# Moving the residual sums, operand builds and squares of an attention output projection, and one head's transposes, to later chunks

### Which function is being tuned?

```python
# first block
hn = rmsnorm(h, mix_norm_g[i])
h = h + nsa_mixer(hn, ...)                    # attention, 16 heads in 4 groups
h = h + swiglu(rmsnorm(h, ffn_norm_g[i]), ffn_w_in[i], ffn_w_out[i])
...
# inside nsa_mixer, per head: three masked softmaxes over bias + scores,
# each weighted by a gate, then
o = (gates[:, :, 0, :, :, None] * o_c + gates[:, :, 1, :, :, None] * o_s
     + gates[:, :, 2, :, :, None] * o_w)
return o.reshape(Bsz, S, N_HEADS * DH) @ w_out
```

### Which lines change?

Four things move in the programs of ScalarE, VectorE and TensorE.

- The first output block: its sum stays in slot 14, its operand is built in slot 15 instead of right behind the sum, and its squares in slot 16 (ScalarE) instead of slot 14.
- The second output block: its sum, operand and squares, which stood between the 16th chunk's step and the 17th's, go into the steps of the third block, on ScalarE behind chunk steps 1 and 4, on VectorE behind steps 0, 1 and 5.
- The third block's operand and squares go into steps 1 and 3 (ScalarE), 1 and 5 (VectorE) of the fourth block. The fourth block's stay where they are, at the end.
- TensorE transposes the very first head's probabilities in slot 4, ahead of the scores of head 2, instead of in slot 3. The other heads' transposes stay.

```diff
@@ ScalarE
         def out_operand(n):
             for f in range(FT):
-                act.wait_ge(taken, n * 2 + B_OUT if not isinstance(n, int) or n else B_OUT + 1)
+                act.wait_ge(taken, n * 2 + B_OUT if n else B_OUT + 1)
                 operand(bass.ds(n * FT + f, 1), FFN)
+
+        def out_square(n):
             square(sq[:, :, :], h[:, bass.ds(n * FT, FT), :], n + 1).then_inc(sq_ready, 1)
 
-
-        splits(Pos(C_OUT), 2 * NB, attentions(3, ATT_SLOTS + 1) | {14: lambda: out_operand(0)})
-        out_operand(1)
-        for n in (2, 3):
-            splits(Pos(C_OUT, n, NB), NB)
-            out_operand(n)
+        splits(Pos(C_OUT), 2 * NB, attentions(3, ATT_SLOTS + 1) | {15: lambda: out_operand(0)})
+        splits(Pos(C_OUT + 2 * NB), NB, {0: lambda: out_square(0), 1: lambda: out_operand(1), 4: lambda: out_square(1)})
+        splits(Pos(C_OUT + 3 * NB), NB, {1: lambda: out_operand(2), 3: lambda: out_square(2)})
+        out_operand(3)
+        out_square(3)
@@ VectorE
             tt(h[:, kts, :], psum(B_OUT + n), h[:, kts, :], ALU.add).then_inc(taken, 1)
-            out_operands(n, B_OUT + n + 1)
...
-        splits(Pos(C_OUT), 2 * NB, heads_out(3, ATT_SLOTS + 1) | {14: first_out, 15: h_squares(0)},
+        splits(Pos(C_OUT), 2 * NB, heads_out(3, ATT_SLOTS + 1) | {14: first_out, 15: lambda: out_operands(0, B_OUT + 1)},
                softmaxes(3, ATT_SLOTS))
-        out_block(1)
-        for n in (2, 3):
+
+        for n, extras in ((2, {0: lambda: out_block(1), 1: lambda: out_operands(1, B_OUT + 2), 2: h_squares(0), 5: h_squares(1)}),
+                          (3, {1: lambda: out_operands(2, B_OUT + 4), 5: h_squares(2)})):
             unit = B_OUT + 2 * n - 2
-            splits(Pos(C_OUT, n, NB), NB, {1: h_squares(n - 1)},
+            splits(Pos(C_OUT + n * NB), NB, extras,
                    half=lambda n=n, unit=unit: add_to_h(unit, bass.ds(n * FT, HT)))
             add_to_h(unit + 1, bass.ds(n * FT + HT, HT))
-            out_operands(n, unit + 2)
+        out_operands(3, B_OUT + 6)
@@ TensorE
         def attention(gi, slot):
             n = slot // 2
             if slot % 2 == 0:
+                if n == 2 and isinstance(gi, int) and gi == 0:
+                    transposes(gi, 0)
                 if n < HPG:
                     scores(gi, n)
             else:
                 if real(gi, n - 2):
                     values(gi, n - 2)
-                if real(gi, n - 1):
+
+                if real(gi, n - 1) and not (n == 1 and isinstance(gi, int) and gi == 0):
                     transposes(gi, n - 1)
```

### What does the profiler show before the change?

One profiled execution on the slowest core, in us unless ns is written; L12 is line 12 of the kernel. 1 busy time (PEld: TensorE's weight loads), 2 busy tenths in 40 slices (PEclk: granted clock), 3 DMA queues, 4 the chain that ended last, 5 costly groups with the idle time before them and its releaser, 6 DMA issues.

```text
span 2169.9 us, 34529 instructions
## 1 busy us (share of the span) xinstructions
PE 2142.8 (99%) x12342; PEld 1886.9 (87%) x12342; DVE 1415.6 (65%) x1844; ACT 1049.6 (48%) x1373; POOL 70.1 (3%) x143
## 2 busy tenths in 40 slices
PE   9999999999999999999999999999999999999996
PEld 8888889888888888888888888888888888888885
DVE  7766665766666666645556677767777676556565
ACT  6464654544444444434444455444454454444453
POOL 1001221000000000000000000000000000000001
PEclk9999999999999999999999999999999999999998
DMA  8575433555555555555555455545555555555552
GB/s 283 189 269 183 135 108 120 185 195 182 197 178 198 189 184 193 174 204 188 190 188 180 153 168 194 183 163 188 187 181 175 174 185 187 186 188 193 186 191 97
DMA packets 108596, 395.53 MB, mean 182 GB/s; under 512 B 12306, under 2 KB 12322, under 8 KB 108512
## 3 DMA queue, kind: packets, MB, share of 16 engines
q1 hardware_dynamic: 106272, 386.97, 53.5%
q0 software_dynamic: 2096, 7.33, 1.0%
q10 hardware_dynamic: 144, 0.04, 0.0%
HBM read 389.83 MB, written 2.13 MB: 181 GB/s over the span
## 4 chain that ended last, share of the span: by engine, by line
PE 96%; DVE 2%; ACT 1%; DMA 0%; issue 0%; POOL 0%; SPq 0%; ACTq 0%
PE set L1387 52%; PE set L1395 27%; PE set L1413 4%; PE set L1419 2%; PE misc L1506 1%; PE set L1373 1%; PE set L1375 1%; PE set L1374 1%; PE misc L1578 1%; PE set L1359 1%; PE set L1361 1%; PE set L1360 1%; PE misc L1564 1%; ACT w_hl L455 1%; DMA h<-in_x 0%; PE misc L1714 0%
## 5 line engine op out<-in xcount | busy, mean ns | idle before, releaser
L729 DVE TENSOR_TENSOR w_hl<-raw,w_hl 128x1024 fp32r<-128x1024 f32 x730 | 887.6, 1225 | 571.9 <-ACT w_hl L455 565.6
L455 ACT ACTIVATE w_hl<-raw 128x1024 fp32r<-128x1024 f32 x730 | 762.2, 1055 | 785.1 <-PE set L1395 359.4
L1387 PE MATMUL set<-x_hl,w_hl 128*128 128x512 f32 x3584 | 873.9, 393 | 1.5 <-DVE t L1088 1.5
L1387 PEld LDWEIGHTS set<-x_hl,w_hl 128*128 128x128 f32 x3584 | 657.7, 189 | 129.2 <-DVE t L1088 1.9
L1395 PEld LDWEIGHTS set<-x_hl,w_hl 128*128 128x128 f32 x3584 | 462.1, 191 | 19.5 <-issue 1.4
L1395 PE MATMUL set<-x_hl,w_hl 128*128 128x256 f32 x3584 | 472.6, 284 | 0.4 <-issue 0.4
L1387 PE MATMUL set<-f_hl,w_hl 128*128 128x512 f32 x704 | 168.7, 391 | 0.0
L462 ACT ACTIVATE cross<-set 128x512 f32<-128x512 f32 (+1 forms) x150 | 87.8, 585 | 135.8 <-PE set L1387 126.4
L1387 PEld LDWEIGHTS set<-f_hl,w_hl 128*128 128x128 f32 x704 | 129.2, 188 | 24.9
L1395 PEld LDWEIGHTS set<-f_hl,w_hl 128*128 128x128 f32 x704 | 90.8, 191 | 3.7
L1413 PE MATMUL set<-w_hl,x_hl 128*128 128x512 f32 x384 | 92.9, 391 | 0.0
(11 more groups left out here) (295 smaller groups left out, 1712.7 us busy)
## 6 DMA issues: line engine op xcount, KB each, us to landing
raw<-in_weights SPq DMA_DIRECT2D x730, 512.0 KB, 4.0
bias_g<-bias POOLq DMA_DIRECT2D x4, 572.0 KB, 3.7
cur<-in_cur POOLq DMA_DIRECT2D x4, 535.0 KB, 3.7
h<-in_x SPq DMA_DIRECT2D x4, 512.0 KB, 8.5
bias<-u_dram POOLq DMA_DIRECT2D x1, 2048.0 KB, 14.0
out<-y_t SPq DMA_DIRECT2D x4, 512.0 KB, 2.7
w<-in_w POOLq DMA_DIRECT2D x1, 256.0 KB, 6.6
vm<-in_causal POOLq DMA_DIRECT2D x1, 192.0 KB, 3.2
```

The source lines that it names most:

```text
L455: a(high, whole, ACT.Copy).then_inc(hi_ready, 1)
L729: tt(low, whole, high.bitcast(F32), ALU.subtract).then_inc(lo_ready, 1)
L1387: last = mm(out[:, f * 2 * S:(f + 1) * 2 * S], w[:, 0, c], hl[:, kt, :, :], start=first and k == 0, stop=low_first, skip_group_check=True)
```

### What were the times without the change?

| | before |
|---|---|
| median of three runs | 2171.41 us |
| the profiled execution, its own time | 2171.7 us |
| its span in the trace | 2169.9 us |
| TensorE (PE) busy | 2142.8 us, 99% |
| VectorE (DVE) busy | 1415.6 us, 65% |
| ScalarE (ACT) busy | 1049.6 us, 48% |
| GpSimd (POOL) busy | 70.1 us, 3% |
| PE's share of the chain that ended last | 96% |
| mean granted clock of TensorE | 0.995 of full speed |

### What was predicted before the run?

TensorE, busy for 99% of the span, was taken to bound the kernel. A gain of 1.6 us less a cost of 0.7 us made it 0.9 us faster, 2170.5 us, with a range of 2168.2 to 2172.2 us.

### Did it help?

New time over old: 0.9988, so close to no change.

The changed kernel takes 2168.25 us (median of 20 runs, 2167.86 to 2169.86). The kernel before, in 20 runs, takes 2170.13 us (2168.28 to 2173.38). The ratio is 0.9988 with a 95% interval of 0.9983 to 0.9994: 0.06% to 0.17% faster, 1.3 to 3.7 us. The median falls by 1.9 us, where 0.9 us was forecast. The forecast started from 2171.41 us, the median of three runs of the kernel before, which is 1.3 us above the median of its 20 runs. The profiled execution of the changed kernel took 2168.16 us.

The account below looks back on a forecast made before the run.

Parts of the forecast that it names:

- The bound: Whole kernel: TensorE, busy for 99% of the span, limits it; the change can give back at most 3.5 us.
- The second wait: TensorE's wait for a weight chunk's low part behind the second output block: goes, minus 1.6 us.
- The first wait: TensorE's 1.9 us wait ahead of the first head's transposes: replaced by some 2.5 us for head 2's mask.
- The cost of 0.7 us: At the first head's values: starting at about 215.3 us instead of 214.51, plus 0.7 us in place of minus 1.9.
- The way to slower: Later copy and exponentials delay splits, spread sums free buffers late: about 2.5 us at each of three places, 2177 us; 2%.
- The sum: Whole kernel: 1.6 us gained at the output projection less 0.7 us lost at the first head, 0.9 us faster.
- the first head's term: Moving the first head's transposes one chunk later: plus 0.7 us, a loss.

### Why was the prediction wrong?

The main cause of the measured outcome is one wait of TensorE that went, of 1.6 us, for the low part of a weight chunk behind the second output block. ScalarE runs its program in order, and in the kernel before the operand and squares of that block stood ahead of the next weight splits, so that TensorE ran out of split weights. With the sums, operands and squares spread and nothing else changed, the stretch of the output projection took 14.89 us in place of 16.70. With ScalarE's part of the second block alone moved behind two splits it took 15.24 us. The move of the first head's transposes gives about 0.15 us beside it.

- The bound, that TensorE limits the kernel and the change can give back no more than two waits, 3.5 us in all: it held, with 1.96 us in the traces and 1.9 us in the medians. The profiled spans differ by 3.5 us only because TensorE's clock was low for longer in one execution than in the other, 1.65 us of it.
- The second wait, for the low part of a weight chunk, was to go and give 1.6 us: right in its mechanism, short in size. It gave 1.82 us. The wait in the list begins at the modelled end of the last matmul and ends at the start of the next. Matmuls that follow without a wait overlap, and this overlap is lost on top: 16 low-part matmuls take 2.08 us in one piece, 1.11 and 1.19 us in two. The 16 and their wait took 386.08 - 382.36 = 3.72 us before, and 384.14 - 382.23 = 1.91 us after.
- The first wait, ahead of the first head's transposes, was to go in name only, since the first head's values would wait for head 2's mask in its place: right. The wait is 1.7 us there. With head 1's exponentials computed ahead of the copies on ScalarE, and all else as in the changed kernel, the mask was done 2.3 us sooner and the wait was gone.
- The cost of 0.7 us that moving the transposes was to have: this is the step that failed. It was to start the values at 215.3 us, and they started at 214.31. With the transposes moved alone, TensorE was 0.15 us sooner at the output projection. Three small terms were wrong to the same side. The chunk ahead of the transposes took 2.6 us (204.76 to 207.39) and not 2.9, which had been read up to the start of the next matmul's record, its weight load included. The chain from the transposes to the mask shrank by 0.6 us and not by 0.2: the mask's first step started 0.09 us behind the start of the shares' step and not 0.40, and its last small step took 0.25 us and not 0.51. And the values were put 0.48 us behind the mask, the distance that they had before. There it was TensorE that came late and not the mask; when they truly wait, they start 0.15 us behind it. Two slips beside these had little weight: the head's transposes ended at 207.72 us and not at 207.50, so the chain was 6.3 us long and not 6.5, and 215.3 less the old start of 214.51 is 0.8 us and not 0.7.
- The way to slower, a wait of about 2.5 us at each of three further places: it did not come. No wait of TensorE beside the one at the values is new.
- The sum was 0.9 us and the gain in the traces 1.96 us. Of the difference, 0.84 us is the first head's term and 0.22 us the second wait's. The measured median, 2168.25 us, lies just inside the low end of the range, 2168.2 us. It is 2.25 us below the forecast, and 1.3 us of that is the starting point, a median of three runs where 20 gave 2170.13 us; only the remaining 1.0 us is the change. That the change stays within 0.2% of the time was right; that it is a gain clear of the noise, of twice the size, was not foreseen.

### What carries over to other kernels?

Where a wait is moved along a chain, take the chain's length from its own records, end to start, and not from where the next engine happened to come: slack that was there before must be taken off. On an engine that runs in order, put the work that waits for another engine behind the work that someone else is about to need, and expect a stall of TensorE to cost a little more than its listed wait: here 1.82 us for a listed 1.58, and 1.9 us for a listed 1.74. When a change is worth 2 us in 2170, compare positions in two traces around the changed place, because the whole span carries differences of the same size that have nothing to do with it, and compare times of runs with the same mean clock.

### What did the runs show of the hardware?

TensorE's clock fell while its record shows it busy for all of the time. What it did at that point, and in some of the traces just before it, was 16 small matmuls over 8 of the 128 partitions, in the kernel before:

```profile
1217.18 4.36 PE L1695 MATMUL misc<-vm,oz 8*128 8x256 f32 x16
```

The granted clock was 0.51 in the 5 us from 1220 us on, close to the lower of its two levels (1.2 of 2.4 GHz). All six traces have such a drop at this place. By the granted clock they cost 1.7 to 3.4 us each, and the times of one kernel lie in groups about 1.6 us apart. The kernel before has a group near 2168.4 us with a mean clock of 0.997, which is what its profiled 2171.7 us would be without the 3.4 us, so some executions may have no drop there. No trace shows one. One trace had a further drop between 30 and 60 us. That the small matmuls cause the drop is argued from its place and was not tried. In the Trainium skill, "TensorE: Matmul & The Clock Gate", section "What's actually happening", the clock has these two levels and is set by how busy TensorE has been; the trace agrees on the levels.

GpSimd's multiply (L412) and VectorE's subtraction (L729), which both read two operands from SBUF, do not overlap freely: started 0.02 us apart, one of them took 1.66 instead of 0.61 us or 1.71 instead of 1.21 us. Which of them was held up differed between executions whose programs were the same up to there, and with it TensorE's wait, 1.9 or 0.8 us. In the Trainium skill, "SBUF — State Buffer", section "SBUF: two separate sides", the two engines share a port pair that the first to start locks for its whole instruction while the other blocks. The two pairs of rows agree that one is held up by the other: the late one ends 0.47 us (GpSimd) and 1.08 us (VectorE) behind the other's end, a little less than its own 0.61 and 1.21 us. They do not show that the first to start wins, since VectorE's record starts 0.02 us ahead in both. With the transposes one chunk later TensorE does not wait for this multiply in the traces, the one with the slow multiply (ending at 206.6 us) and the one with the fast (205.4 us) alike.
